# PEER row dots: broadcast rows on VectorE, or turned rows on TensorE with first-tile ownership

## The chip, the cores and the metric

One Trainium2 chip; the program runs on its 8 cores, each with 32 of the 256 tokens, and no core talks to another. The metric is the device time of one execution in microseconds (us), that of the slowest core. Engines: PE is TensorE, DVE is VectorE, ACT is ScalarE, POOL is GpSimd, SP is SyncE.

## The reference

One layer of a streaming encoder with d = 2048. The first part (RMSNorm, a combined projection, a gMLP group, latent attention, an output projection) ends in `x`; the change lies in the second part, product-key retrieval of single-neuron experts:

```
x = x + peer_ffn(rmsnorm(x, norm_ffn_g), w_q, subkeys, u_tab, v_tab)

def retrieve(xblk):                                   # peer_ffn, per block of tokens
    q = (xblk @ w_q).reshape(t, 8, 2, 128)
    s = einsum('thpd,hpnd->thpn', q, subkeys)         # 8 heads, 2 halves, 128 keys
    sv, si = top_k(s, 16)                             # then top 16 of the 16 x 16 sums
    experts = ...                                     # (t, 8, 16) of 16384 experts
    g = softmax(top_s)
    a = gelu(einsum('thkd,td->thk', u_tab[experts], xblk))
    return einsum('thk,thkd->td', g * a, v_tab[experts])
```

A core has 32 tokens x 8 heads x 16 = 4096 picks. A row of `u_tab` or `v_tab` is 2048 float32, 8 KB. Everything that reaches the output is float32, but for a bfloat16 split of the tokens named below.

## The kernel before, in words

**Everything up to the retrieval** streams weights (65.9 MB) through a ring of 14 slots of 1 MB, SP issuing the loads. The query projection w_pq has 16 slots (two halves of 4 heads); after each half come the key scores (`key_scores`), the two top-16 searches on DVE (`top_keys`, `top_pairs`, `expert_of_pairs`), and the index tile `idx` (L819).

**Tiles.** The 4096 picks are 32 tiles of 128: tile n has half n // 16 of the heads and the two tokens of pair n % 16, so a partition is one (token, head, k). A tile needs 128 gathered rows of u (1 MB) and of v (1 MB). POOL's loop (L386 to L423) issues the indirect gathers in the order of `GATHERS` (L81): u of tiles 0 to 16 (`LAG` = 17), then v0, u17, v1, u18 and so on, the last v's alone. There are `HOMES` = 17 places of 1 MB for them (the 14 slots and three others). Gather g >= 17 waits for `freed` of gather g - 17 (L401): the dots of a u tile, or the adds of a v tile.

**u, before.** For tile n, PE's `spread_tokens` (L1135) spreads the tile's two tokens over the partitions with four products (96 rows, 512 columns, bfloat16: x was split in three bfloat16 parts, `x_rows`, by DVE) into banks 4 to 7. DVE's `row_dots` (L789) multiplies the gathered rows with them and sums (two instructions of 128 x 1024 at L796). ACT applies Gelu (L534) and multiplies with the gates (L536).

**Ownership, before.** An expert may be picked in several tiles. `one_hots` and `tabulate` build a table of the last tile that has each expert (half 1 overrides half 0, L842); `look_up` (PE) and `look` (DVE) read it back in groups of 4 tiles, and `place_block` (DVE, L763) writes `idx_v`: an absent index (skipped by the bounds check) where another tile owns the expert. So u is loaded in full (L422), v for owners only (L419). ACT's L542 builds `shares`, PE's `spread_coefficients` (L1199) moves each pick's coefficient to its owner's tile and place, with the one-hot `hot_place` of DVE's `mark_places` (L830), and DVE's `collect` (L834) adds it to `coefs`.

**v.** PE's `add_rows` (L1208, products at L1215) multiplies `coefs` (32 tokens) with the 128 rows, four column groups of 512 columns side by side; it trails the dots by `LAG` tiles. The last two tiles come in pieces (`LAST_ORDER`), after which DVE adds the residual and three stores go out.

The order of each engine is that of its program text: the loop over tiles on PE begins at L1237 after `tabulate(1)` and `spread_gates(1)`.

Of the kernel before, what the change touches and what calls it, by code (L numbers as in the profile page):

```python
# [18 lines left out]
F32 = mybir.dt.float32  # L19
# [29 lines left out]
PARTS = 3  # L49
# [6 lines left out]
LAG = 17  # L56
# [4 lines left out]
BLOCKS = [(0, 4), (4, 16), (16, TILES)]  # L61
# [24 lines left out]
SHARE_BANKS = [3, 1]  # L86
GATE_BANKS = [2, 1]
LATE_LOOKS = {n: n - 1 for n in range(2, GROUP + 1)} | {n: n - 10 for n in range(14, 14 + GROUP)}

OUT_ORDER = list(range(HEADS, KD)) + list(range(HEADS))  # L90

# [18 lines left out]
GAIN_ROWS, N_GAIN_ROWS = spans([("ffn", QC), ("v", GW // QUADS), ("q", QK), ("kr", ROPE)])  # L110
# [5 lines left out]
def build(nc, d, out):  # L116
# [8 lines left out]
    with ctx:  # L125
# [40 lines left out]
        dot = sb("dot", [P, 2, TILES])  # L166
        dot_act = sb("dot_act", [P, TILES])
        coef = sb("coef", [P, 2, 2])
# [5 lines left out]
        idx_v = sb("idx_v", [P, TILES], U32)  # L174
# [32 lines left out]
        x_rest, x_rows, ht2, qs, qst = cut(xt, [((D,), F32), ((D,), BF16), ((KD, T), F32), ((2, NKEYS), F32), ((2, P), F32)])  # L207
# [6 lines left out]
        subkeys, pick_row, coefs = cut(ht, [((2 * HEADS, NKEYS), F32), ((PAIRS, 2, P // 2), BF16), ((TILES, T), F32)])  # L214
# [10 lines left out]
        def gain_row(name):  # L225
# [12 lines left out]
            "xn_ready x_copied x_rows_set x2_turned h2_out qs_out qs_turned qst_out sc_ready sc_out top_sub gate_exp picks_ready gates_ready picks_mm gates_mm gates_set "  # L238
            "idx_ready pick_row_set xb_ready dots acts coef_ready v_used y_ready y_sent dve_step pool_step "
            "mask_set x_quad_mm x_quad_out piece_used codes_set coefs_set hot_ready table_mm table_out turned_mm turned_out table_ready look_mm looked idx_v_ready tiles_hot "  # L240
            "token_gates_set first_dots coef_set places_hot shares_ready shares_mm").split()}
# [25 lines left out]
        def freed(n):  # L267

            if n < G0:
                return S["w_used"], n + 1  # L270
            what, tile = GATHERS[n - G0]
            return (S["dots"] if what == "u" else S["v_used"]), tile + 1
# [68 lines left out]
        def _(pool):  # L341
# [10 lines left out]
            for half in range(HALVES):  # L352
                ns, base = slice(half * PAIRS, (half + 1) * PAIRS), CODE0 + half * CODE_HALF
                G.iota(own_code[:, ns], [[CODE_STEP, PAIRS]], base=base, channel_multiplier=1, allow_small_or_imprecise_dtypes=True)
                ins = G.iota(tile_code[:, ns], [[CODE_STEP >> 7, PAIRS]], base=base >> 7, channel_multiplier=0, allow_small_or_imprecise_dtypes=True)
# [4 lines left out]
            pool.wait_ge(S["rows_set"], 2)  # L360
# [17 lines left out]
            pool.wait_ge(S["patterns_set"], 1)  # L378

            pool.wait_ge(S["w_used"], OUT0)  # L380
            G.tensor_tensor(pick_row, pattern("parity").unsqueeze(2).unsqueeze(1).to_broadcast((P, PAIRS, 2, P // 2)),
                            pattern("pair_of").unsqueeze(2).unsqueeze(3).to_broadcast((P, PAIRS, 2, P // 2)), ALU.mult).then_inc(S["pick_row_set"], 1)

            G.memset(coefs, 0.0).then_inc(S["coefs_set"], 1)

            for g, (what, tile) in enumerate(GATHERS):  # L386
                half, pair = divmod(tile, PAIRS)

                if what == "u":
                    pool.wait_ge(S["idx_ready"], half + 1)  # L390
                else:
                    pool.wait_ge(S["idx_v_ready"], 1 + [a <= tile < b for a, b in BLOCKS].index(True))

                if g < SLOTS:
                    pool.wait_ge(*freed(G0 + g - SLOTS))
                elif g == SLOTS + 1:
                    pool.wait_ge(S["x_rows_set"], 1)
                elif g == SLOTS + 2:
                    pool.wait_ge(S["sc_ready"], HALVES)
                elif g >= HOMES:  # L400
                    pool.wait_ge(*freed(G0 + g - HOMES))  # L401
# [16 lines left out]
                elif what == "v":  # L418
                    G.indirect_dma_start(home(G0 + g), None, d["peer_v"], bass.IndirectOffsetOnAxis(idx_v[:, tile:tile + 1], 0),  # L419
# [7 lines left out]
        def _(act):  # L427
# [11 lines left out]
            for m in range(2):  # L439
                A(gain_rows[:, m * QC:(m + 1) * QC], bank[4 + m], ACT.Copy).then_inc(S["rows_set"], 1)  # L440
# [66 lines left out]
            act.wait_ge(S["xn_ready"], 1)  # L507
# [23 lines left out]
            for n in range(TILES):  # L531
                act.wait_ge(S["first_dots"], n + 1)
                act.wait_ge(S["dots"], n + 1)
                A(dot_act[:, n:n + 1], dot[:, 1, n:n + 1], ACT.Gelu_apprx_tanh, bias=dot[:, 0, n:n + 1]).then_inc(S["acts"], 1)  # L534
                act.wait_ge(S["acts"], n + 1)
                A(coef[:, n % 2, :], token_gates[:, n, :], ACT.Copy, scale=dot_act[:, n:n + 1]).then_inc(S["coef_set"], 1)  # L536
                act.wait_ge(S["coef_set"], n + 1)
                act.wait_ge(S["tiles_hot"], 1 + [a <= n < b for a, b in BLOCKS].index(True))
                if n >= 2:
                    act.wait_ge(S["shares_mm"], n - 1)  # L540
                for a in range(2):
# [794 lines left out]
```

## Time and profile before

| | us |
|---|---|
| median of 3 runs (lowest, highest) | 401.18 (400.16, 402.87) |
| the profiled execution's own time | 400.87 |
| its span, slowest core (core 6) | 399.0 |
| the other cores' spans | 396.3 to 398.5 |
| PE busy | 291.4 |
| DVE busy | 185.5 |
| ACT busy | 72.5 |
| POOL busy | 75.8 |

The span is from the first to the last instruction of a core; the program's time has 1.9 us more around it. Busy times of engines overlap. The granted clock says at which of two levels TensorE ran: 1.00 is 2.4 GHz, 0.50 is 1.2 GHz. A float32 product of PE shows as two instructions, a transpose as one. All rows are of core 6.

### The profile page before, as it was taken

The numbers are of one execution on the slowest core, as the hardware profiler recorded it, in microseconds if no ns is written. First come the engines' busy times: TensorE is split into PE (matmuls) and PEld (weight loads), VectorE is DVE, ScalarE is ACT, GpSimd is POOL, SyncE is SP. The second block draws the span as 40 slices with busy tenths as digits, with TensorE's granted clock in tenths as the row PEclk, the third lists the DMA queues.
The fourth block names the chain that finished last, engine by engine and source line by source line (L and its number), as shares of the span: only waits on it lengthen the run. The fifth ranks groups of instructions, "written<-read, shape, count | busy, mean of one in ns | idle before, by whom it ended". The sixth has DMA issues, their size and how long they took to land. (4 is left out here: it accounts for less than half of the span.)

```text
span 399.0 us, 4540 instructions; the slowest of 8 cores (396.3 to 399.0 us)
## 1 busy us (share of the span) xinstructions
PE 291.4 (73%) x1657; PEld 112.1 (28%) x1657; DVE 185.5 (46%) x521; ACT 72.5 (18%) x197; POOL 75.8 (19%) x94
## 2 busy tenths in 40 slices
PE   1899779999997934648663476788878857575666
PEld 0345436346332201213222322323222212110002
DVE  1560035440004102373868889999989944500001
ACT  1400313222003000002003242334124322200000
POOL 2000020000004000000232227233137633240000
PEclk9999969998999876755686555555559975565556
DMA  7999999999999999999999999999999999999993
GB/s 220 316 334 325 334 333 330 338 331 330 336 332 335 347 334 333 338 345 331 328 344 322 333 342 339 335 338 333 324 334 330 332 335 339 333 338 328 337 313 129
DMA packets 15886, 129.76 MB, mean 325 GB/s; under 512 B 2364, under 2 KB 3004, under 8 KB 4032
## 3 DMA queue, kind: packets, MB, share of 16 engines
q1 hardware_dynamic: 6048, 65.93, 49.7%
q0 software_dynamic: 9520, 63.38, 47.3%
q8 instruction: 13, 0.21, 0.2%
q10 hardware_dynamic: 296, 0.16, 0.2%
q14 instruction: 9, 0.07, 0.1%
HBM read 132.93 MB, written 0.26 MB: 334 GB/s over the span
## 5 line engine op out<-in xcount | busy, mean ns | idle before, releaser
L796 DVE CUSTOM_DVE_ANT_0 ring<-ring,psum 128x1024 f32<-128x1024 f32 x56 | 66.0, 1216 | 18.9 <-DMA ring<-in_peer_u,idx 17.5
L1144 PE MATMUL psum<-xt,ht 96*128 96x512 bf16 x128 | 57.4, 553 | 17.9 <-DVE dot L796 16.1
L1215 PE MATMUL psum<-ring,ht 128*32 128x512 f32 x200 | 42.3, 931 | 18.1 <-DMA ring<-in_peer_v,idx_v 18.1
L422 POOL DMA_INDIRECT ring<-in_peer_u,idx x28 | 26.7, 953 | 117.8 <-DVE idx L819 70.9
L882 PE MATMUL psum<-ring,xt 128*32 128x256 f32 x256 | 25.3, 556 | 18.2 <-DMA ring<-in_w_pq 18.2
L1036 PE MATMUL psum<-ring,ht 128*128 128x512 f32 x64 | 32.9, 638 | 0.0
L419 POOL DMA_INDIRECT ring<-in_peer_v,idx_v x25 | 24.9, 995 | 26.3 <-DVE dot L796 14.8
L1144 PEld LDWEIGHTS psum<-xt,ht 96*128 96x128 bf16 x128 | 9.1, 111 | 61.7 <-DVE dot L796 55.5
L882 PE MATMUL psum<-ring,mixt 128*32 128x512 f32 x128 | 19.6, 752 | 8.1 <-DMA ring<-in_w_out 8.1
L914 PE MATMUL psum<-ring,ht 128*128 128x320 f32 x64 | 23.8, 499 | 0.0
L534 ACT ACTIVATE dot_act<-dot 128x1 f32<-128x1 f32 x32 | 9.4, 294 | 69.0 <-DVE dot L796 69.0
L1205 PEld LDWEIGHTS psum<-early 128*128 128x128 f32 x64 | 15.6, 278 | 19.6 <-issue 16.0
L559 DVE CUSTOM_DVE_ANT_0 sq<-sq 128x1024 f32<-128x1024 f32 x1 | 3.5, 3492 | 34.8 <-ACT sq L496 34.8
L1205 PE MATMUL psum<-early 128*128 128x64 f32 (+31 forms) x64 | 16.0, 340 | 4.8 <-DVE early L832 2.6
L882 PE MATMUL psum<-ring,ht 128*32 128x128 f32 (+1 forms) x256 | 17.5, 347 | 1.9 <-DVE ht L581 1.9
L882 PEld LDWEIGHTS psum<-ring,xt 128*32 128x32 f32 x256 | 10.0, 151 | 31.2 <-DMA ring<-in_w_pq 17.3
L542 ACT ACTIVATE early<-early,coef 128x32 f32<-128x32 f32 (+31 forms) x64 | 16.3, 302 | 13.0 <-DVE early L782 12.0
L865 DVE TENSOR_TENSOR x<-psum,x 128x512 f32<-128x512 f32 x1 | 0.7, 692 | 38.6 <-PE psum L1215 38.6
L1215 PEld LDWEIGHTS psum<-ring,ht 128*32 128x32 f32 x200 | 5.1, 131 | 38.2 <-issue 37.7
L1036 PEld LDWEIGHTS psum<-ring,ht 128*128 128x128 f32 x64 | 11.4, 198 | 13.6 <-issue 13.6
L914 PEld LDWEIGHTS psum<-ring,ht 128*128 128x128 f32 x64 | 11.8, 206 | 6.6 <-issue 4.3
L672 DVE TENSOR_TENSOR x<-psum,x_quad 128x512 f32<-128x512 f32 x1 | 0.7, 693 | 23.4 <-PE psum L882 23.4
(253 smaller groups left out, 335.4 us busy)
## 6 DMA issues: line engine op xcount, KB each, us to landing
ring<-in_w_z SPq DMA_DIRECT2D x8, 2048.0 KB, 29.1
ring<-in_w_out SPq DMA_DIRECT2D x8, 2048.0 KB, 19.7
ring<-in_w_pq SPq DMA_DIRECT2D x7, 2048.0 KB, 41.9
ring<-in_w_lat SPq DMA_DIRECT2D x4, 1664.0 KB, 22.6
ring<-in_w_uq SPq DMA_DIRECT2D x4, 768.0 KB, 34.6
xt<-in_xt SPq DMA_DIRECT2D x2, 1024.0 KB, 11.2
ring<-in_w_ukv SPq DMA_DIRECT2D x2, 1024.0 KB, 37.8
ring<-in_w_pq SPq DMA_DIRECT2D x2, 1024.0 KB, 39.8
```

The costliest lines, as they stand in the source:

```text
L419: G.indirect_dma_start(home(G0 + g), None, d["peer_v"], bass.IndirectOffsetOnAxis(idx_v[:, tile:tile + 1], 0), bounds_check=ABSENT - 1, oo ...
L422: G.indirect_dma_start(home(G0 + g), None, d["peer_u"], bass.IndirectOffsetOnAxis(idx[:, half, pair:pair + 1], 0)).then_inc(rows_in[g % HO ...
L534: A(dot_act[:, n:n + 1], dot[:, 1, n:n + 1], ACT.Gelu_apprx_tanh, bias=dot[:, 0, n:n + 1]).then_inc(S["acts"], 1)
L542: ins = A(shares[:, n % 2, n:TILES, a], hot_tile[:, n, n:TILES], ACT.Copy, scale=coef[:, n % 2, a:a + 1])
L559: return V.tensor_tensor_reduce(junk_, x, x, 1.0, 0.0, ALU.mult, ALU.add, st[:, cols])
L796: V.tensor_tensor_reduce(home(use)[:, cs], home(use)[:, cs], psum[:, 4 + 2 * a:6 + 2 * a, :].rearrange("p b n -> p (b n)"), 1.0, 0.0, ALU. ...
L882: ins = MM(psum[T * j:T * (j + 1), b, 0:width], stationary, moving[:, j * width:(j + 1) * width], start=first, stop=last)
L914: ins = MM(bank[1 + b][:, 0:KVC], ht[:, k, b * P:(b + 1) * P], w[:, a * LAT + Q_RANK:(a + 1) * LAT], start=k == 0, stop=k == KD - 1)
L1036: MM(bank[4 + m], ht[:, k, 0:P], w[:, GW + m * QC:GW + (m + 1) * QC], start=k == 0, stop=k == KD - 1)
L1144: ins = MM(bank[4 + j], pick_row[0:PARTS * T, n % PAIRS].rearrange("p a n -> p (a n)"), x_rows[0:PARTS * T, QC * j:QC * (j + 1)], start=Tr ...
L1205: MM(bank[SHARE_BANKS[n % 2]][:, 0:2 * (TILES - n)], hot_place[:, n % 2, :], shares[:, n % 2, n:TILES, :].rearrange("p r a -> p (r a)"), s ...
L1215: ins = MM(psum[T * j:T * (j + 1), 2, :], coefs[:, n, :], w[:, :, j, :], start=n == 0, stop=n == TILES - 3)
```

## The change

**Dots.** For each u tile n, PE now turns the 16 blocks of 128 x 128 (`turn_rows`, four at a time into bank 4 or 5), ACT or DVE copies each bank back over the rows (`keep_turned_rows`: ACT takes all four quarters of tiles 0 to 3, then the even ones), and PE multiplies the turned rows with all 32 tokens (`dot_rows`: per quarter four products of 128 columns in four column groups; the tokens are `ht2`, 32 columns, stationary). ACT copies the result (`keep_dots`), PE adds the four groups and turns it back (`add_dots`), ACT applies Gelu (`activate`). The products for `spread_tokens`, DVE's `row_dots`, the bfloat16 split (`copy_tokens` and five DVE passes), POOL's `pick_row` and memset, and ACT's L534 and L536 go.

**Ownership.** The codes descend, and half 0 overrides half 1, so the first tile owns. u of tiles 16 to 31 is gathered with the owners' index `idx_own`; u of tiles 0 to 15 in full; v for owners as before. The look-ups go in the order of tiles 16 to 31, then 0 to 15, two groups a slot in slots 0 to 3; blocks are placed in slots 0, 1 and 3.

**Coefficients.** The gates alone are spread, three tiles a slot in slots 5 to 15 (`spread_gate_shares`, one product for a tile of half 0, two for half 1, accumulated in banks 1 and 3), and DVE's `mix` multiplies them with the activations. `LAG` is 20: v0 is gathered after u19, and `add_rows(0)` comes in slot 20.

```diff
-LAG = 17
+LAG = 20
-BLOCKS = [(0, 4), (4, 16), (16, TILES)]
+BLOCKS = [(PAIRS, PAIRS + GROUP), (PAIRS + GROUP, TILES), (0, PAIRS)]
+LOOKS = [4, 5, 6, 7, 0, 1, 2, 3]
+LOOK_SLOTS = len(LOOKS) // 2
+SHARE_SLOT = LOOK_SLOTS + 1
+MIX_SLOT = SHARE_SLOT + 11
+EARLY = MIX_SLOT - 2
+TURN_BANKS = [4, 5]
+DOT_BANKS = [6, 7]
...
+def shared_in(slot):
+    first = 3 * (slot - SHARE_SLOT)
+    return [n if slot >= SHARE_SLOT and n < TILES else None for n in range(first, first + 3)]
+def looked_in(slot):
+    return [2 * slot, 2 * slot + 1, None] if slot < LOOK_SLOTS else [None] * 3
+def act_keeps(q):
+    return q // 4 < LOOK_SLOTS or q % 2 == 0
...
 # POOL
-                if what == "u":
-                    pool.wait_ge(S["idx_ready"], half + 1)
+                if what == "u" and half == 0:
+                    pool.wait_ge(S["idx_ready"], 1)
                 else:
-                    pool.wait_ge(S["idx_v_ready"], 1 + [a <= tile < b for a, b in BLOCKS].index(True))
+                    pool.wait_ge(S["idx_own_ready"], 1 + block_of(tile))
...
-                elif what == "v":
-                    G.indirect_dma_start(home(G0 + g), None, d["peer_v"], bass.IndirectOffsetOnAxis(idx_v[:, tile:tile + 1], 0),
+                elif what == "v" or half:
+                    G.indirect_dma_start(home(G0 + g), None, d["peer_v" if what == "v" else "peer_u"], bass.IndirectOffsetOnAxis(idx_own[:, tile:tile + 1], 0),
...
 # ACT
+            for slot in range(TILES + 2):
+                first, second, third = shared_in(slot)
+                share_gates(first)
+                keep_turned_rows(slot, 0)
+                share_gates(second)
+                keep_turned_rows(slot, 1)
+                if slot >= 2:
+                    activate(slot - 2)
+                share_gates(third)
+                keep_turned_rows(slot, 2)
+                keep_turned_rows(slot, 3)
+                if 1 <= slot <= TILES:
+                    keep_dots(slot - 1)
...
 # DVE
+            def mark_places(n):
+                if n >= 2:
+                    dve.wait_ge(S["shares_mm"], n - 1)
                 V.tensor_scalar(hot_place[:, n % 2, :], key_count[:, :], place[:, 1, n:n + 1], None, ALU.is_equal).then_inc(S["places_hot"], 1)
+            def keep_turned_rows(n, c):
+                q = 4 * n + c
+                if n < TILES and not act_keeps(q):
+                    dve.wait_ge(S["u_turned"], q + 1)
+                    V.tensor_copy(home(USE_OF["u", n])[:, c * QC:(c + 1) * QC], turn_bank(q)).then_inc(S["dve_kept"], 1)
+            for slot in range(TILES + 2):
+                mark_places(first)
+                keep_turned_rows(slot, 1)
+                mark_places(second)
+                mark_places(third)
+                if early is not None:
+                    look(early)
+                keep_turned_rows(slot, 3)
+                if late is not None:
+                    look(late)
+                if slot in (0, 1, LOOK_SLOTS - 1):
+                    place_block((0, 1, LOOK_SLOTS - 1).index(slot))
+                if slot == MIX_SLOT:
+                    dve.wait_ge(S["shares_mm"], TILES)
+                    mix(0, EARLY)
+                elif slot > MIX_SLOT:
+                    mix(slot - 3, slot - 2)
...
 # PE
+            def turn_rows(n, c):
+                use, q = USE_OF["u", n], 4 * n + c
+                if c == 0:
+                    pe.wait_ge(*landed(use))
+                if q >= len(TURN_BANKS):
+                    pe.wait_ge(*kept(q - len(TURN_BANKS)))
+                for j in range(QUADS):
+                    k = QUADS * c + j
+                    ins = turn(turn_bank(q)[:, j * P:(j + 1) * P], home(use)[:, k * P:(k + 1) * P], ident)
+                ins.then_inc(S["u_turned"], 1)
+            def dot_rows(n, c):
+                pe.wait_ge(*kept(4 * n + c))
+                for j in range(QUADS):
+                    k = QUADS * c + j
+                    ins = MM(psum[T * j:T * (j + 1), dot_bank(n), 0:P], ht2[:, k, :], rows[:, k * P:(k + 1) * P], start=c == 0, stop=c == 3)
+                if c == 3:
+                    ins.then_inc(S["u_dots"], 1)
...
+            for slot in range(TILES + 2):
+                turn_rows(slot, 0)
+                dot_rows(slot - 1, 0)
+                if slot >= 2:
+                    add_dots(slot - 2)
+                spread_gate_shares(first)
+                turn_rows(slot, 1)
+                dot_rows(slot - 1, 1)
+                spread_gate_shares(second)
+                if early is not None:
+                    look_up(early)
+                turn_rows(slot, 2)
+                dot_rows(slot - 1, 2)
+                spread_gate_shares(third)
+                turn_rows(slot, 3)
+                dot_rows(slot - 1, 3)
+                if late is not None:
+                    look_up(late)
+                if slot >= LAG:
+                    add_rows(slot - LAG)
```

## Rows read from the trace of the kernel before

**Rows 1.** The page: GB/s in 40 equal slices, the queues, the HBM line.
```profile
GB/s 220 316 334 325 334 333 330 338 331 330 336 332 335 347 334 333 338 345 331 328 344 322 333 342 339 335 338 333 324 334 330 332 335 339 333 338 328 337 313 129
...
q0 software_dynamic: 9520, 63.38, 47.3%
...
HBM read 132.93 MB, written 0.26 MB: 334 GB/s over the span
```

**Rows 2.** Timeline of DVE: the first dot, at the first landing.
```profile
207.30 1.22 DVE L796 CUSTOM_DVE_ANT_0 ring<-ring,psum 128x1024 f32<-128x1024 f32 x1 [3.54 <-DMA ring<-in_peer_u,idx]
```

**Rows 3.** Timeline of POOL: gathers issued on the landing of u3 and of u10.
```profile
217.66 1.10 POOL L422 DMA_INDIRECT ring<-in_peer_u,idx  x1 [2.58 <-DMA ring<-in_peer_u,idx]
...
239.32 0.94 POOL L422 DMA_INDIRECT sq<-in_peer_u,idx  x1 [2.01 <-DMA ring<-in_peer_u,idx]
```

**Rows 4.** Timeline of PE where its loop over tiles begins.
```profile
230.31 0.55 PE L1124 MATMUL psum<-patterns,picks 128*128 128x16 f32 x2
```

**Rows 5.** Timeline of PE: four transposes at 1.2 GHz, then four at 2.4 GHz.
```profile
53.31 1.12 PE L942 MATMUL psum<-patterns,early 128*128 128x128 f32 x4 [0.18 <-DVE early L603]
...
155.22 0.66 PE L1079 MATMUL psum<-patterns,x 128*128 128x128 f32 x4 [0.83 <-DVE x L672]
```

**Rows 6.** Groups by line: mean ns of one of these transposes.
```profile
L942 PE MATMUL psum<-patterns,early 128*128 128x128 f32 x4 | 1.1, 435 | 0.2 <-DVE early L603 0.2
...
L1079 PE MATMUL psum<-patterns,x 128*128 128x128 f32 x4 | 0.7, 286 | 0.8 <-DVE x L672 0.8
```

**Rows 7.** Timeline of PE: products of 128 columns; then a share product and an add of 512.
```profile
209.27 1.08 PE L1106 MATMUL psum<-ht,xt 128*32 128x128 f32 x16 [0.47 <-ACT xt L521]
...
326.56 0.44 PE L1205 MATMUL psum<-early 128*128 128x12 f32 x2
326.93 1.94 PE L1215 MATMUL psum<-ring,ht 128*32 128x512 f32 x8
```

**Rows 8.** Groups by line: weight loads of shares, bank copies, place mark, look-up.
```profile
L1205 PEld LDWEIGHTS psum<-early 128*128 128x128 f32 x64 | 15.6, 278 | 19.6 <-issue 16.0 <-ACT early L542 3.3
...
L832 DVE TENSOR_SCALAR early<-key_count,early 128x128 f32<-128x128 bf16 x32 | 9.3, 295 | 0.3
L758 DVE SCALAR_TENSOR_TENSOR sq<-key_count,early,psum 128x128 f32<-128x128 bf16 x32 | 9.2, 342 | 0.7 <-PE psum L1175 0.7
...
L637 DVE TENSOR_SCALAR early<-psum 128x512 f32<-128x512 f32 x1 | 0.7, 692 | 5.2 <-PE psum L990 5.2
...
L489 ACT ACTIVATE early<-psum 128x512 f32<-128x512 f32 x1 | 0.6, 597 | 2.1 <-PE psum L1016 2.1
```

**Rows 9.** Timeline of PE: a wait for ACT's copy of a bank.
```profile
212.95 0.38 PE L1159 MATMUL psum<-early 128*128 128x128 bf16 x4 [0.24 <-ACT early L513]
```

**Rows 10.** Timeline of DVE: a block placed, first and last instruction, 9 in all.
```profile
231.75 0.17 DVE L767 TENSOR_SCALAR early<-early 128x4 uint32<-128x4 uint32 x1
...
233.11 0.29 DVE L782 TENSOR_TENSOR early<-early,tile_code 128x128 f32<-128x128 f32 x1
```

**Rows 11.** Windows: stretch, busy us (x) of PE, PEld, DVE, ACT, POOL, granted clock, DMA.
```profile
250.00:260.00 10.00, 7.99 (x21) 3.24 (x22) 9.73 (x23) 3.88 (x14) 2.88 (x3) 0.50 0.98 334
...
300.00:320.00 20.00, 18.00 (x102) 5.13 (x102) 18.96 (x44) 8.32 (x31) 14.28 (x15) 1.00 1.00 330
```

**Rows 12.** Timeline of PE around the rise of the clock, and before its fall.
```profile
294.50 1.94 PE L1215 MATMUL psum<-ring,ht 128*32 128x512 f32 x8
296.37 1.57 PE L1144 MATMUL psum<-xt,ht 96*128 96x512 bf16 x4
...
298.01 1.07 PE L1215 MATMUL psum<-ring,ht 128*32 128x512 f32 x8
...
324.59 0.87 PE L1144 MATMUL psum<-xt,ht 96*128 96x512 bf16 x2 [3.48 <-DVE dot L796]
```

**Rows 13.** Groups by line: the dots on DVE that go, and their tokens on PE.
```profile
L796 DVE CUSTOM_DVE_ANT_0 ring<-ring,psum 128x1024 f32<-128x1024 f32 x56 | 66.0, 1216 | 18.9 <-DMA ring<-in_peer_u,idx 17.5 <-PE psum L1144 1.3
L1144 PE MATMUL psum<-xt,ht 96*128 96x512 bf16 x128 | 57.4, 553 | 17.9 <-DVE dot L796 16.1
```

More of the change, by code:

```diff
@@ L271, in freed, with kept, turn_bank, dot_bank @@
             what, tile = GATHERS[n - G0]
-            return (S["dots"] if what == "u" else S["v_used"]), tile + 1
+            return (S["u_dots"] if what == "u" else S["v_used"]), tile + 1
+        def kept(q):
+            return S["act_kept" if act_keeps(q) else "dve_kept"], sum(act_keeps(m) == act_keeps(q) for m in range(q + 1))
+        def turn_bank(q):
+            return bank[TURN_BANKS[q % len(TURN_BANKS)]]
+        def dot_bank(n):
+            return DOT_BANKS[n % len(DOT_BANKS)]
         def counted(eng, s):
@@ L438, in _ @@
             act.wait_ge(S["rows_spread"], 1)
-            for m in range(2):
-                A(gain_rows[:, m * QC:(m + 1) * QC], bank[4 + m], ACT.Copy).then_inc(S["rows_set"], 1)
+            A(gain_rows[:, :], bank[4], ACT.Copy).then_inc(S["rows_set"], 1)
             for c in range(4):
@@ L528, in _ @@
             keep_turned(1)
[L531 to L538, printed above, removed]
+            def keep_turned_rows(n, c):
+                q = 4 * n + c
+                if n < TILES and act_keeps(q):
+                    act.wait_ge(S["u_turned"], q + 1)
+                    A(home(USE_OF["u", n])[:, c * QC:(c + 1) * QC], turn_bank(q), ACT.Copy).then_inc(S["act_kept"], 1)
@@ new lines, in _ @@
+            keep_gates(1)
+            dve.wait_ge(S["table_out"], HALVES)
+            V.copy_predicated(table1, table.bitcast(mybir.dt.uint16), table).then_inc(S["table_ready"], 1)
+            for slot in range(TILES + 2):
+                first, second, third = shared_in(slot)
+                early, late, _ = looked_in(slot)
+                mark_places(first)
[14 more added lines that the diff above has]
+                    mix(slot - 3, slot - 2)
@@ L864, in _ @@
+            mix(TILES - 1, TILES)
             dve.wait_ge(S["v_used"], TILES - 2)
@@ L899, in _ @@
             pe.wait_ge(S["quarter_rows_in"], 16)
-            for m in range(3):
+            for m in range(2):
                 n = min(QC, N_ROWS - P - m * QC)
@@ L1233, in add_last_pieces @@
                     ins.then_inc(S["piece_used"], 1)
-            look_up(0)
             spread_gates(1)
-            for n in range(1, TILES):
-                spread_tokens(n)
-                if n in LATE_LOOKS:
-                    look_up(LATE_LOOKS[n])
-                if n >= 2:
-                    spread_coefficients(n - 2)
-                if n >= LAG:
-                    add_rows(n - LAG)
-            for n in range(TILES - LAG, TILES - 2):
+            pe.wait_ge(S["table_out"], 1)
+            for slot in range(TILES + 2):
+                first, second, third = shared_in(slot)
+                early, late, _ = looked_in(slot)
+                turn_rows(slot, 0)
[17 more added lines that the diff above has]
+                    add_rows(slot - LAG)
+            for n in range(TILES + 2 - LAG, TILES - 2):
                 add_rows(n)
-                if n < TILES - LAG + 2:
-                    spread_coefficients(n + LAG - 2)
             add_last_pieces()
```

199 lines of the change are left out of this document (80 added, 119 removed).

## The prediction

> **What bounds the kernel now.** I read the page's GB/s line first. It lies between 313 and 347 in every slice but the first and the last, so the DMA engines set the pace from the first weights to the last rows of v [rows 1]. The queue line says what the second half moves: 63.38 MB of gathered rows [rows 1]. Their pace shows at POOL: the gather that waits for u3 starts at 217.66, the one that waits for u10 at 239.32, so a full tile takes 21.66 / 7 = 3.09 us [rows 3]. u0 landed at 207.30 [rows 2], so gathered data began to flow at 204.2. The dots on DVE cost 2 x 1.22 us a tile and their tokens on PE 57.4 / 32 = 1.8 [rows 13], both under 3.09. Nothing the change removes from DVE, PE, ACT or POOL is on the path; what it can win is bytes, and what it can lose is a place for a gather to land in.
>
> **Bytes.** Of the 63.38 MB, u is 32 x 128 x 8192 B = 33.55 MB; the other 29.8 MB, 3640 rows at most, are v of owners. The slices are as flat where v has absent rows, so an absent row costs no time [rows 1]. Counted on the reference's own inputs, core 6 has 3618 different experts, 1911 of them in half 0. So u of half 1 shrinks from 2048 to 1707 rows: 341 rows, 2.79 MB, at 334 GB/s 8.4 us. v keeps its number. If the DMA stays the bound: 400.87 - 8.4 = 392.5 us. (All sums start from the profiled execution, 400.87; the median of the runs is 0.3 above it, which I ignore.) The shorter list of gain rows, the removed passes on DVE and POOL before the tiles and their PE products lie beside weight transfers: 0.
>
> **When must PE be done?** A gather needs the place of the 17th before it. u now frees a place only after its turned dots. With LAG 20, slots 0 to 19 free one place each; only from slot 20 on do two come free in a slot. The DMA's calendar, if never held up: 16 tiles of 3.09, 4 of 107 rows (2.58), then 8 pairs of v (119 rows, 2.88) and u (2.58): 204.2 + 49.4 + 10.3 + 43.7 = 307.6. The next gather takes u19's place, which is free when slot 20 has done `dot_rows(19)`. With about 1 us for POOL's issue [rows 3], slot 20 must be through by 306.5. PE enters the loop behind its product at 230.31 [rows 4], without the look-up before it, at about 229.8; table and gates come as before. So 21 slots have 76.7 us, 3.7 each.
>
> **What a slot costs PE.** Four transposes took 1.12 us at 1.2 GHz and 0.66 at 2.4 [rows 5]; less one transpose (0.435, 0.286) [rows 6], a third each: 0.23 and 0.12 us. Sixteen: 3.7 or 2.0. Eight products of 128 columns took 1.08 at 1.2 GHz, and an add of 512 columns 1.94 at 1.2 and 1.07 at 2.4 [rows 7, 12]; a fourth of the add without its tail is 0.43 or 0.21, for four products side by side. Four groups: 1.7 or 0.85. `add_dots`, as one share product, 0.5 or 0.23 [rows 7]. A slot is 5.9 us of work at 1.2 GHz, 3.1 at 2.4.
> The exchange over two banks hardly adds to this: turning 0.5, its tail 0.2, the copy 0.69 on DVE or 0.60 on ACT [rows 8], 0.24 until PE goes on [rows 9] are 1.6 us for two quarters, 3.1 to 3.2 a slot; I take 3.1. The trace has no such exchange: below, 2.8 (ACT's copies alone), above 4.3, if nothing of it overlaps with dots.
> - Slots 0 to 4 also carry look-ups. The second look-up of a slot waits for DVE's first (4 x 0.27 = 1.1, rows at 0.34 that overlap [rows 8]), which in slots 1 and 2 stands behind the second `look` of the slot before and `place_block` (231.75 to 233.40, 1.7 us [rows 10]): 1.1 + 1.7 + 1.1 and 0.9 of handing over, 4.8. Slot 4 has the block of slot 3 ahead of its bank copy: 4.6. Slot 0 at 1.2 GHz 4.6, slot 3 3.6. Sum 22.4.
> - Slots 5 to 15: 48 share products, bound by their weight loads (2 x 0.278 at 1.2 GHz [rows 8]); 0.5 each, or 0.23 at 2.4: 11.0 in all. In each of these slots DVE marks the second tile's places behind its bank copy of quarter 1, and PE stands at `spread_gate_shares(second)` for it: tail 0.2, copy 0.69, mark 0.30 [rows 8], handing over 0.2, less dots 0.2: 1.2. Behind PE stand the next turn, hence both copying engines. 11 x (3.1 + 1.2) + 11.0 = 58.3.
> - Slots 16 to 20: 5 x 3.1 + 0.85 for `add_rows(0)` = 16.4.
> At 2.4 GHz that is 97.1 us, slot 20 through at 326.9, 20.4 late. From slot 21 on a slot (4.0) frees two places for which the DMA needs 5.5, so nothing more is lost, and nothing is caught up, for the DMA had no reserve. 392.5 + 20.4 = 412.9, **413 us**. What sets the end here is PE in the first 21 slots, then the DMA.
>
> **Which clock?** In 250 to 260 PE was busy 8.0 of 10 us and stayed at 1.2 GHz; in 300 to 320 it was busy 18.0 of 20 at 2.4 [rows 11]. The clock rose behind an add and token products without a pause (294.50 to 298) and had fallen after 3.48 us of idling [rows 12]. The new loop is much denser on PE than 250 to 260, since PE is what is late, and has no pause over 1.2 us. I take 2.4 GHz from the first slots on. The transposes of the trace are groups of four [rows 5], too short to show whether a stretch made mostly of them raises the clock.
> The Trainium skill, page "TensorE: Matmul & The Clock Gate", Part 4 (PE-mode transpose), says that transposes do not engage the full clock, not counting as busy work. By it the last rival below would be the forecast, near 500 us; the page's own sentence is about bfloat16, and no run here shows it.
>
> **Rivals.**
> 1. *The DMA stays the bound: 392.5 us.* It needs 21 slots within 76.7 us. For it: pure PE work at 2.4 GHz is 21 x 3.1 + 11.0 + looks, about 78, only just over. Against it: DVE's queue order makes PE stand 11 times. If the mark waits (13.2) and half of the stalls around the look-ups (3) vanish, 20.4 falls to 4; the point is a mean slot of 3.7 us. Between it and the forecast lies 397 to 403, where gain and stalls cancel.
> 2. *The clock is mixed: about 440.* With slots 5 to 15 at 1.2 GHz: 11 x (5.9 + 0.8) + 24 = 97.7 instead of 58.3, slot 20 at 366.3, 59.8 late: 452. With half of them so, 432. For it: in these slots PE waits and loads weights, and it starts at 1.2 GHz [rows 11].
> 3. *1.2 GHz throughout: about 500.* Slots 0 to 4: 30.9; 5 to 15: 97.7; 16 to 20: 31.2; slot 20 at 389.6, 83 late. Slots 21 to 31 then take 5.9 + 1.7 = 7.6 for 5.5 us of DMA: 23 more. 392.5 + 83 + 23 = 499.
> 4. *Absent rows of u cost time as if loaded* (the saving does not come): 421. The flat GB/s line speaks against it; it is in the forecast's range.
>
> **How the numbers follow.** The forecast (403 to 428, ends from the exchange at 2.8 and from 4.3 in the five slots that have nothing else) 0.42; mixed clock 0.17; low clock 0.15; between (397 to 403) 0.12; DMA-bound 0.14. A measurement of this kernel can tell about 1%, 4 us, from no change. Faster by over 1% 0.14, within 1% 0.12, slower by over 1% 0.74. The range runs from 396, which leaves out most of rival 1, to 482, which takes in the mixed clock and leaves out most of the low one; the forecast's own range is 403 to 428.
>
> **What would show it.** DMA queue of gathers: 60.6 MB instead of 63.38 (wrong: the ownership step). GB/s: flat until about 290, then one to three slices clearly under 300 and POOL waiting for PE's products in 290 to 330 (if flat to the end: rival 1). PE line of turns in slots 16 to 20 every 3.1 us, in slots 5 to 15 every 5 to 6, with waits for DVE's marks of 1 us; the granted clock at 1.00 from about 240 on. If it is 0.50 there, rivals 2 or 3. DVE's dots (64 x 1.216 = 78 us) give way to 56 bank copies of 0.69, 39 us. The prediction is wrong at its root if slot 20 ends before 307.

## The result and the profile after

The changed kernel takes 436.45 us (median of four executions, 429.56 to 446.82) where the kernel before takes 401.3 in the same session. Two of the four, 437.21 and 446.82 us, count as slow executions, and ratios here leave such executions out: the other two give 1.078, 95% interval 1.063 to 1.092. It is slower, as forecast, but by 31 us (35 by the medians) and not by 12. The profiled execution is that of 437.21 us. The cores differ in it; three of the eight:

```profile
core 4: 419.8 us, clock 0.906
core 5: 435.3 us, clock 0.847
core 6: 423.1 us, clock 0.871
```

Seven cores end between 419.8 and 426.7 us, core 5 alone at 435.3, with the lowest clock. So there are two things to explain: why an ordinary core is late (core 6, which the prediction was made for), and what happened to core 5. The page first, of core 5: the granted clock and the HBM rate by slice, the queue of the gathers, the bytes in all.

```profile
PEclk9999889988998556666658999975556999999999
...
GB/s 234 331 321 340 337 339 331 341 323 334 339 337 337 337 333 337 340 340 332 328 337 338 328 340 296 192 165 84 93 90 144 198 245 324 320 322 337 340 411 197
...
q0 software_dynamic: 9520, 60.69, 41.1%
...
HBM read 132.93 MB, written 0.26 MB: 306 GB/s over the span
```

The gather queue moves 60.69 MB here; on core 6 it moves 60.66 instead of 63.38 [rows 1]: the saving is there, 2.72 MB. (The HBM line says 132.93 MB before and after, so it does not count the rows left out.) But the rate, flat before [rows 1], falls to 84 to 198 GB/s in slices 26 to 32, some 76 us. The DMA engines had too little work. Why, shows at POOL, whose gathers have to wait for a free home (core 6, its timeline; idle time and its releaser in brackets), and in the waits of core 6 (us in all, times, longest):

```profile
264.65 0.99 POOL L449 DMA_INDIRECT ring<-in_peer_v,idx_own  x1 [4.42 <-PE psum L1246]
270.06 0.99 POOL L449 DMA_INDIRECT ring<-in_peer_u,idx_own  x1 [4.42 <-PE psum L1246]
...
328.69 0.99 POOL L449 DMA_INDIRECT ring<-in_peer_v,idx_own  x1 [3.00 <-PE psum L1246]
332.69 0.99 POOL L449 DMA_INDIRECT ring<-in_peer_u,idx_own  x1 [3.00 <-PE psum L1246]
336.68 0.99 POOL L449 DMA_INDIRECT ring<-in_peer_v,idx_own  x1 [3.00 <-PE psum L1246]
337.97 0.99 POOL L449 DMA_INDIRECT ring<-in_peer_u,idx_own  x1 [0.30 <-issue]
```

```profile
POOL ring L449 <- PE psum L1246: 85.7, 24, 5.1
...
PE psum L1263 <- DVE early L873: 7.8, 11, 0.7
```

From 248 on one gather starts per slot, 5.4 us apart, later 6.1, then 4.0, released by the last dot group (L1246) of the slot; 85.7 us of waiting in 24 waits. The first pair of gathers, one straight behind the other, comes at 336.68: slot 20 is through. The prediction's calendar had this gather due at 307.6, 29.1 us earlier. The second view's other line is the forecast wait of the second share product behind DVE's mark: 11 times, 7.8 us in all.

A slot without shares or looks and one with shares, TensorE's timeline of core 6 (start, duration that overlaps with the next row, engine, line, operation):

```profile
320.70 0.41 PE L1253 MATMUL psum<-patterns,ht 128*128 128x32 f32 x2
320.95 0.63 PE L1233 MATMUL psum<-patterns,ring 128*128 128x128 f32 x4
321.51 0.42 PE L1246 MATMUL psum<-ht,xt 128*32 128x128 f32 x8
321.87 0.66 PE L1233 MATMUL psum<-patterns,ring 128*128 128x128 f32 x4
...
324.69 0.41 PE L1253 MATMUL psum<-patterns,ht 128*128 128x32 f32 x2
```

```profile
264.88 0.39 PE L1263 MATMUL psum<-early 128*128 128x32 f32 x2
265.11 0.63 PE L1233 MATMUL psum<-patterns,ring 128*128 128x128 f32 x4
265.67 0.43 PE L1246 MATMUL psum<-ring,xt 128*32 128x128 f32 x8
266.81 0.38 PE L1263 MATMUL psum<-early 128*128 128x32 f32 x2 [0.71 <-DVE early L873]
```

Start to start, a turned quarter takes 0.56 to 0.59 us, a group of dots 0.36, `add_dots` 0.25: 3.99 us a slot (320.70 to 324.69), with no idle time. In the share slot PE stands 0.71 us for the mark. The clock of both cores (windows: stretch, its length, busy us of PE, PEld, DVE, ACT and POOL with their instructions, granted clock, DMA share, GB/s; core 6, then core 5):

```profile
300.00:310.00 10.00, 8.57 (x105) 6.06 (x102) 3.17 (x9) 3.77 (x13) 0.99 (x1) 1.00 0.55 187
```

```profile
280.00:290.00 10.00, 8.58 (x98) 6.13 (x98) 3.05 (x8) 4.48 (x18) 1.97 (x2) 0.95 0.52 164
290.00:300.00 10.00, 9.52 (x66) 6.62 (x66) 1.96 (x5) 3.11 (x11) 0.98 (x1) 0.50 0.37 122
310.00:320.00 10.00, 9.52 (x66) 6.62 (x68) 1.97 (x5) 3.14 (x10) 0.98 (x1) 0.50 0.25 84
330.00:340.00 10.00, 10.00 (x111) 6.17 (x111) 3.29 (x5) 4.00 (x9) 1.97 (x2) 0.83 0.34 102
```

Core 6 does its share slots at 2.4 GHz. Core 5 falls to 1.2 GHz at 289 and comes back at 333, when its plain slots begin; its share slots take 10.0 us where core 6's take 6.1. Its slot 20 comes 17 us after core 6's, its end 12 us. Such falls are not peculiar to this execution: that of 435.70 us has cores 0 and 7 at a mean clock of 0.866 and 0.861, with the latest ends, 433.9 and 430.6.

### The profile page after: what moved, and what is told of

The parts are those of the page before. It is cut to its first block, busy times and chain, and to the rows that moved or that the text cites. A ratio compares the mean times of both kernels' runs of the same rounds, so it can differ in the third digit from the quotient of the medians.

```text
span 435.3 us, 7486 instructions; the slowest of 8 cores (419.8 to 435.3 us)
## 1 busy us (share of the span) xinstructions
PE 356.9 (82%) x3151; PEld 192.0 (44%) x3151; DVE 133.5 (31%) x429; ACT 109.4 (25%) x268; POOL 71.8 (16%) x92
## 3 DMA queue, kind: packets, MB, share of 16 engines
q0 software_dynamic: 9520, 60.69, 41.1%
HBM read 132.93 MB, written 0.26 MB: 306 GB/s over the span
## 4 chain that ended last, share of the span: by engine, by line
PE 63%; DMA 24%; DVE 10%; issue 1%; ACT 1%; POOLq 0%; POOL 0%; SPq 0%; DVEq 0%; ACTq 0%
DMA ring<-in_w_pq 17%; PE psum L1233 16%; PE psum L1246 9%; PE psum L1085 7%; PE psum L931 7%; PE psum L963 5%; PE psum L1263 4%; DMA ring<-in_peer_v,idx_last 3%; PE psum L1274 3%; DMA ring<-in_w_lat 3%; PE psum L1253 3%; PE psum L1011 2%; PE psum L1022 2%; DVE sq L809 2%; DVE ring L880 2%
## 5 line engine op out<-in xcount | busy, mean ns | idle before, releaser
L1233 PE MATMUL psum<-patterns,ring 128*128 128x128 f32 x432 | 74.6, 299 | 1.2 <-DVE ring L880 1.2
L1233 PEld LDWEIGHTS psum<-patterns,ring 128*128 128x128 f32 x432 | 53.4, 159 | 18.4 <-issue 16.6
L880 DVE COPY ring<-psum 128x512 f32<-128x512 f32 x46 | 31.8, 691 | 83.6 <-PE psum L1233 83.6
L565 ACT ACTIVATE ring<-psum 128x512 f32<-128x512 f32 x62 | 36.8, 596 | 53.6 <-PE psum L1233 53.4
L1246 PE MATMUL psum<-ring,xt 128*32 128x128 f32 x864 | 48.8, 302 | 0.0
L449 POOL DMA_INDIRECT ring<-in_peer_v,idx_own x26 | 25.7, 987 | 68.5 <-PE psum L1246 63.4
L1274 PE MATMUL psum<-ring,ht 128*32 128x512 f32 x208 | 25.7, 594 | 3.8 <-DMA ring<-in_peer_v,idx_own 3.8
L1263 PE MATMUL psum<-early 128*128 128x32 f32 x96 | 21.3, 340 | 6.9 <-DVE early L873 6.9
L1246 PEld LDWEIGHTS psum<-ring,xt 128*32 128x32 f32 x864 | 17.8, 112 | 20.4 <-issue 19.9
L931 PEld LDWEIGHTS psum<-ring,xt 128*32 128x32 f32 x256 | 10.3, 154 | 30.9 <-DMA ring<-in_w_pq 19.0
L578 ACT ACTIVATE early<-early,token_gates 128x16 f32<-128x16 f32 (+1 forms) x64 | 16.3, 309 | 2.0 <-PE psum L1263 2.0
```

The lines of the kernel that those rows point to most:

```text
L449: G.indirect_dma_start(home(G0 + g), None, d["peer_v" if what == "v" else "peer_u"], bass.IndirectOffsetOnAxis(idx_own[:, tile:tile + 1], ...
L565: A(home(USE_OF["u", n])[:, c * QC:(c + 1) * QC], turn_bank(q), ACT.Copy).then_inc(S["act_kept"], 1)
L578: ins = A(shares[:, n % 2, 0:many, a], hot_tile[:, n, 0:many], ACT.Copy, scale=token_gates[:, n, a:a + 1])
L880: V.tensor_copy(home(USE_OF["u", n])[:, c * QC:(c + 1) * QC], turn_bank(q)).then_inc(S["dve_kept"], 1)
L931: ins = MM(psum[T * j:T * (j + 1), b, 0:width], stationary, moving[:, j * width:(j + 1) * width], start=first, stop=last)
L1233: ins = turn(turn_bank(q)[:, j * P:(j + 1) * P], home(use)[:, k * P:(k + 1) * P], ident)
```

## Experiments

The chips of the sessions differ: the kernel before takes 396 us on some and 402 on another. So runs are compared within a session, or by the ratio. A slot with shares is a "share slot", one with turns and dots alone a "plain slot"; their lengths are from one `add_dots` to the next. The kernels of e2, e8, e9 and e13 leave dots out and are there for their time alone.

| run | median us | before there | ratio [95%] |
|---|---|---|---|
| e1_marks | 417.55 | 396.0 | 1.055 [1.050, 1.059] |
| e2_quarter | 432.53 | same | 1.090 [1.084, 1.096] |
| e3_all_u | 434.3 | same | 1.084 [1.077, 1.090] |
| e4_lag17 | 431.94 | same | 1.077 [1.072, 1.082] |
| a1_changed | 432.75 | 401.9 | 1.076 [1.071, 1.081] |
| e5_marks_lag17 | 416.91 | same | 1.036 [1.032, 1.041] |
| e6_ahead | 420.61 | same | 1.043 [1.038, 1.049] |
| e8_half_columns | 454.27 | same | 1.130 (of the medians) |
| e9_turn_products | 456.75 | 396.3 | 1.153 [1.149, 1.156] |
| e10_ahead19 | 412.64 | same | 1.043 [1.039, 1.047] |
| e11_bf16_shares | 404.21 | same | 1.019 [1.015, 1.023] |
| e12_lag17_all_u | 415.36 | same | 1.047 [1.045, 1.050] |
| e8_again | 442.58 | 396.1 | 1.116 [1.111, 1.122] |
| e13_quarter_products | 421.39 and 434.50 (two executions) | same | 1.064 and 1.097 |
| e5_again | 411.92 | same | 1.040 [1.033, 1.048] |
| e12_again | 414.75 | same | 1.047 [1.044, 1.051] |

**Marks first.** DVE marks all three tiles of a slot before its bank copy:

```diff
                 mark_places(first)
-                keep_turned_rows(slot, 1)
                 mark_places(second)
                 mark_places(third)
+                keep_turned_rows(slot, 1)
```

> DVE marks the places of all three tiles of a slot before it copies its bank. Theory A (PE is late in the slots before add_rows(0), and each us taken from them comes off the end until nothing is late): the 11 waits of 0.7 to 0.8 us at the second share product go, slots 5 to 15 shrink from 5.4 and 6.1 to about 4.65 and 5.35 us, slot 20 ends 8 us earlier, and an undisturbed core's span falls from 423 to 415. Theory B (the waits only cover the exchange over the two banks, which then waits in their place): slots stay within 0.3 us and the time stays.

Core 0's share slots went from 5.4 and 6.1 us (changed kernel) to 4.7 and 5.3, in eleven slots. Core 6 in 280 to 290:

```profile
280.00:290.00 10.00, 10.00 (x121) 7.23 (x121) 3.83 (x9) 5.01 (x18) 1.62 (x2) 1.00 0.57 193
```

PE is busy throughout, and after 248 us no core falls until the tail; all spans lie between 408.6 and 412.7. Eleven slots of 0.7 to 0.8 us less are some 8 us: so much one line of order cost the change on a core that keeps its clock. It goes with the falls too. Where the marks stand behind the copy and the dots are whole (the changed kernel twice, e3, e4), 12 of 18 executions have a core with a mean clock under 0.87; with the marks first and whole dots (e1, e5, e6, e10, e11, e12 and the repeats) 3 of 34 have, all in e12_lag17_all_u, and there three or four cores of one die together.

**Fewer dots.** Three of four dot products are left out, then, in another kernel, every product takes 64 of its 128 columns:

```diff
-                    ins = MM(psum[T * j:T * (j + 1), dot_bank(n), 0:P], ht2[:, k, :], rows[:, k * P:(k + 1) * P], ...
+                    ins = MM(psum[T * j:T * (j + 1), dot_bank(n), 0:P // 2], ht2[:, k, :], rows[:, k * P:k * P + P // 2], ...
```

> Left out: the dot products of quarters 0 to 2 of every u tile (12 of 16 products), so the dots are wrong; turns and bank copies stay. Theory A (a slot is PE work, 0.56 us a turned quarter and 0.36 a group of dot products): a plain slot falls from 3.97 to about 2.9 us if the exchange over two banks allows it, and the last us are lost no more to PE: 393 to 397 us. Theory B (the exchange turn, copy, turn is the bound, as the prediction had it): a plain slot stays at 3.1 or above. Clock: if transposes do not hold TensorE at 2.4 GHz, slots 16 to 19 fall to 1.2 GHz here, where they are nearly all of PE's work.

> Marks first, and each of the 16 dot products of a tile with 64 of its 128 columns of turned rows (the dots of rows 64 to 127 are left out, so the output is not the reference's). If the group of four dot products (0.36 us at 2.4 GHz) is bound by its stationary loads of 32 columns, the plain slot stays at 3.9 to 4.0 us; if by the moving columns, each group falls to about 0.2 us and the plain slot to the exchange's 3.3 us, as where 12 of 16 products were left out.

At 2.4 GHz the plain slot is 3.99 us with all dots, 3.56 with half the columns, 3.3 with a quarter of the products. In the last, PE waits for a bank copy, so the exchange with the copying engines binds (e2_quarter, core 6), and the 2.9 us and the 393 to 397 us of the expectation did not come. Beside it a group of 64 columns (e8_again, core 0):

```profile
327.61 0.63 PE L1233 MATMUL psum<-patterns,ring 128*128 128x128 f32 x4 [0.31 <-DVE ring L880]
```

```profile
307.89 0.32 PE L1246 MATMUL psum<-ring,xt 128*32 128x64 f32 x8
308.14 0.66 PE L1233 MATMUL psum<-patterns,ring 128*128 128x128 f32 x4
```

Half the columns save 0.11 us a group, and neither answer of the second expectation holds: the group costs 0.25 us for 64 columns and 0.36 for 128. Drawn as a straight line through these two, about 0.14 us would not depend on the columns (an estimate); what that part is, no run shows. Yet both kernels, with less for PE to do, were slow. In the second, seven of eight cores went to 1.2 GHz at 251 to 258 and stayed some 90 us. The eighth, which stayed at 2.4 GHz, had a span of 399.6 us beside 441 to 451 of the others.

**Does the kind of instruction matter to the clock?** First all turned blocks are made by an ordinary product with the unit matrix, on top of the 64-column dots; then, in a session with that kernel itself, one block in four (the diff shows the second):

```diff
-                    ins = turn(turn_bank(q)[:, j * P:(j + 1) * P], home(use)[:, k * P:(k + 1) * P], ident)
+                    to, rows = turn_bank(q)[:, j * P:(j + 1) * P], home(use)[:, k * P:(k + 1) * P]
+                    ins = MM(to, rows, ident, start=True, stop=True) if j == 0 else turn(to, rows, ident)
```

> The run with 64 of 128 columns in each dot product (on which seven of eight cores fell to 1.2 GHz at 251 to 257 us and stayed there for some 90 us, though TensorE was busy in 10.0 of every 10 us), with each turned row block made by an ordinary product with the unit matrix as the moving operand in place of the transpose instruction. The dots of rows 64 to 127 are left out as before. Theory T (transposes bear less on the clock than products do, and the dots' columns held it): no core stays at 1.2 GHz for more than 10 us after 257, the plain slot grows from 3.6 us to 4.2 to 4.9 (ordinary products of 128 columns take 0.21 us and more at 2.4 GHz against 0.14 to 0.15 of a turn), and the time falls from 454 us to 425 to 440. Rival N (the kind of instruction is nothing to the clock; shorter work in a share slot is what loses it): six cores or more fall again, share slots of 9 us and more, 470 us or more.

> Marks first and 64 of 128 columns in each dot product (the dots of rows 64 to 127 are left out), once more, beside the next one on the same chip. If the loss of the clock goes with the kernel: six cores or more at 1.2 GHz from 251 to 257 us for more than 60 us, 445 to 460 us. If it was the chip: no core for more than 10 us, about 400 us.

> The same with one block in four of each turn made by an ordinary product with the unit matrix, three by the transpose instruction as before (the dots of rows 64 to 127 are left out here too). A turned quarter of a tile takes 0.56 us at 2.4 GHz by transposes and 1.07 by products, so this adds 0.13 per quarter, 0.5 us per slot. Theory T (transposes bear less on the clock than products): at most two cores fall for more than 10 us, and though TensorE has more to do the time falls from 454 to 405 to 430 us. Rival N (the kind of instruction is nothing to the clock): as many cores fall as in e8_again, and the time is 1 to 5% longer than there.

Without transposes no core fell in the share slots (clock 0.898 to 0.922 over the spans, 1.00 from 246 us to the end of the loop; all 32 core spans of its four executions are at 0.898 or more), but a quarter's turn took 1.09 us instead of 0.56, the plain slot 5.6 instead of 3.56: my 4.2 to 4.9 and 425 to 440 us were wrong, the clock was right. Side by side on one chip, core 6 in the windows 250 to 260 and 300 to 310, with transposes alone:

```profile
250.00:260.00 10.00, 8.46 (x79) 6.31 (x72) 4.57 (x12) 3.90 (x14) 0.99 (x1) 0.67 0.97 333
300.00:310.00 10.00, 10.00 (x76) 7.50 (x74) 2.73 (x7) 3.60 (x12) 0.99 (x1) 0.50 0.35 117
```

and with one block in four as a product (the execution of 421.39 us):

```profile
250.00:260.00 10.00, 8.95 (x114) 6.94 (x114) 5.40 (x18) 4.97 (x17) 1.77 (x2) 1.00 0.97 332
300.00:310.00 10.00, 10.00 (x120) 8.11 (x119) 3.40 (x9) 5.14 (x18) 1.98 (x2) 1.00 0.50 146
```

PE is busy in both, 10.0 of 10. With transposes alone five of eight cores were at 1.2 GHz for some 90 us (spans 432.6 to 439.4; the undisturbed ones 391.6 to 401.9). With one block in four as a product none fell for more than about 10 us, and none in the share slots; all spans were 412.4 to 419.6, though each slot grew by 0.65 us. That is one of its two executions. In the other, 434.50 us, cores 0 to 3 had a mean clock of 0.806 to 0.811 and spans of 429.4 to 432.7, the other four 0.893 to 0.906 and 416.7 to 418.5; why, is open, for only the first was profiled. By mean clocks, 19 of 32 core spans of e8_again are under 0.82, 4 of 16 of this kernel, none of 32 without transposes. So the kind of instruction bears on the clock, as the step from e8 to all products shows; how much one block in four does is not shown by two executions. Nor do these runs tell whether it is fewer transposes or more ordinary products that counts, for each swap does both. The Trainium skill, page "TensorE: Matmul & The Clock Gate", Part 4 (PE-mode transpose), says that the full clock does not engage for transposes, which do not count as busy in the same way; these runs agree with its direction. It does not hold alone here: the loop of turns and dots did rise to 2.4 GHz at 231 to 234 us on all cores of the changed kernel, and where three of four dot products were gone, cores came back from 1.2 to 2.4 GHz in the plain slots, whose PE time is mostly turns.

**The calendar.** Lag 17 in place of 20 (the v sum starts three slots earlier, so does the second free home per slot), alone, and with the marks first:

```diff
-LAG = 20
+LAG = 17
```

> LAG 17 instead of 20: v0 is gathered after u16, and add_rows(0) comes in slot 17. Theory A (what counts is when the slot before the first double release ends, against the DMA's calendar): slot 17 ends at about 325 on core 6 against a calendar of 300, 25 us late instead of 30: 5 us faster than the changed kernel, about 418 undisturbed. Theory B (total PE work counts): no difference.

> The changed kernel itself, once more, beside the variants of this call on one chip, since the chips differ by 1 to 2% in what their DMA moves. Expected 430 to 445 us, ratio to the kernel before 1.07 to 1.10, plain slots (a tile's turn and dots without gate shares) of 3.9 to 4.0 us at 2.4 GHz.

> The marks ahead of VectorE's bank copy, and the sum of the v rows 17 slots behind the turn in place of 20. Theory of the calendar (the time past the floor is how late the slot is in which the first v tile's home comes free): both gains add, marks first took the time to 1.055 of before, the lag alone took 5 us or more, so 410 to 413 us where before is 396 (ratio 1.035 to 1.045). Rival (what is left is not lateness of a slot, but the work after the loop): the lag adds nothing to the marks, ratio 1.05 to 1.06.

Alone, the cores that kept their clock (2, 4, 5 and 7) ended at 408.8 to 415.6, where a kernel with lag 20 of the same session had 418.1 to 424.7 on such cores (e3_all_u; it also loads u in full, for which the last pair below gives 2.8 us): 8 us less on the mean, some 5 of them by the lag. Marks and lag together, with the changed kernel on the same chip: 432.75 to 416.91. The gains add: 1.036 is under the 1.05 to 1.06 of the rival. a1_changed shows the second phenomenon again: now cores 1 and 6 were at 1.2 GHz from 300 to 334 (spans 436.5 and 436.1, the others 419.6 to 425.9). Which cores fall changes from run to run.

**Two tiles ahead.** `turn_rows` of tiles 0 and 1 moves into PE's idle time before `tabulate(1)`, all later slots come two earlier; with lag 20, then 19:

```diff
             tabulate(0)
+            pe.wait_ge(S["table_out"], 1)
+            for m in range(6):
+                turn_rows(m // 4, m % 4)
             spread_picks(1)
+            for m in range(6, 4 * AHEAD):
+                turn_rows(m // 4, m % 4)
             tabulate(1)
```

> Marks first, and the first two u tiles turned 12 us earlier, in TensorE's idle time between the two halves' tables (210.5 to 220 us of core 6), so that every later slot comes two slots (some 8.6 us) earlier; lag 20 as in the change. Calendar theory: the end moves by as much as slot 20, 8 to 9 us from the 1.055 of marks first, so ratio 1.03 to 1.035. Rival (slots 0 to 3 are set by VectorE's looks and placements, not by TensorE): the looks come as late as before and the share slots with them, slot 20 moves by less than 3 us, ratio 1.045 to 1.055. Rival (rows of u not landed that early): TensorE waits at the first turns for the gather, and less than half is gained.

> Marks first, two u tiles turned ahead, and lag 19 in place of 20 (17 can't be: the sum needs the gate shares of the slots before). Calendar: slot 19 begins 3 us later than slot 17 did with lag 17, its deadline lies two gathers of 3.1 us later, so 3 to 4 us better than 1.036: ratio 1.025 to 1.03. Rival (the lag gains nothing once tiles are turned ahead): 1.04 to 1.045, as the run with lag 20.

Both missed: 1.043 twice. Slot 20 of core 6 began at 320.7; marks and lag 17 on that chip extrapolate to 326 (slot 17 at 314.0 and three plain slots), so 5 us were won and not 8 to 9, and against lag 17 the longer lag cost them back. In the second run cores 4 to 7 were at 1.2 GHz for 3 to 7 us, up to 247 to 249, in slots 4 to 6. On cores 4 to 6 TensorE had idled 3 to 5 us between 238 and 245 for ScalarE, whose own waits the trace puts down to "remote", 2 to 5 us, and whose cause I did not settle. Core 0, which had neither, ended at 399.6, core 5 at 410.8.

**Share products in bf16**, on top of that (the gates are rounded to bf16; the rows are of core 6):

```diff
-            ((TILES, TILES), F32), ((2, P), F32), ((2, TILES, 2), F32),
+            ((TILES, TILES), F32), ((2, P), BF16), ((2, TILES, 2), BF16),
```

> The same, with the marks and the gate shares held in bf16 (the gates are rounded to bf16, so the sum is less exact): TensorE's three to six products with one-hot marks in a share slot should fall from 0.23 us each towards 0.06, the share slot from 4.65 and 5.3 us to 4.0 to 4.3, eleven slots save 7 to 9 us, and the end moves by that: ratio 1.003 to 1.012. Rival (share slots are bound by the exchange with ScalarE, which makes the shares, not by TensorE's products): share slots stay above 4.5, ratio 1.02 or more. Rival (with less to do TensorE falls to 1.2 GHz in the share slots, as in both runs with smaller dots): 1.06 or more.

```profile
270.78 0.18 PE L1278 MATMUL psum<-early 128*128 128x32 bf16 x1
270.81 0.63 PE L1239 MATMUL psum<-patterns,ring 128*128 128x128 f32 x4
271.37 0.43 PE L1261 MATMUL psum<-ring,xt 128*32 128x128 f32 x8
```

A share product now takes 0.03 us from start to start instead of 0.23, all share slots 4.1 us. This is the cleanest test of the calendar: on core 0, slot 20 begins at 306.1 instead of 315.1, 9.0 us earlier, and the span ends at 390.1 instead of 399.6, 9.5 earlier; the time falls by 8.4. Here a microsecond of slot time before slot 20 is a microsecond of the end. The ratio, 1.019, stays above my 1.003 to 1.012, since the step it stands on (e10) had missed by as much. No version here beats the kernel before.

**Are the rows left out worth time?**

```diff
-                elif what == "v" or half:
+                elif what == "v":
```

> u of tiles 16 to 31 is loaded in full again, 2.8 MB more; everything else as changed. Theory A (DMA is the bound again from slot 20 on): the 12 tiles gathered from then on cost 12 x 0.5 = 6 us, those gathered before nothing: about 430 undisturbed, 6 more than the changed kernel. Theory B (PE sets the time to the end, so the saved bytes are worth nothing): no difference.

> Marks first and lag 17, with u of tiles 16 to 31 gathered in full (no rows left out; the output is the same). Theory L (bytes saved while TensorE is late are worth nothing; only those in the last stretch, in which the queue is never idle, count, about half of 2.79 MB, 4 us): ratio 1.04 to 1.05 where rows left out gave 1.036. Rival (the bytes count in full, 8.4 us): 1.055 to 1.06. Rival (they count for nothing): 1.033 to 1.039.

> Marks first and lag 17, with the rows of u left out, beside the next one on the same chip: 412 to 417 us.

> Marks first and lag 17, with u of tiles 16 to 31 gathered in full. Theory L (only bytes saved in the last stretch, in which the queue is never idle, count): 2 to 5 us more than e5_again. Rival (in full): 8 us more. Rival (for nothing): within 1 us.

On one chip, e12_again takes 414.75 us and e5_again 411.92: by the medians the rows left out are worth 2.8 us. The two overlap (414.06 to 416.51 and 410.08 to 415.4; ratios 1.044 to 1.051 and 1.033 to 1.048), so the worth may be nothing, but it is not 8.4. It fits the theory that a saved byte buys nothing while PE is late, and that only the gathers behind slot 17, where the DMA engines are busy throughout, pay for it (core 6 of e5_again: DMA share 0.55 in 280 to 310, 0.95 to 1.01 in 320 to 360). The first two runs had no partner on their chip (e3_all_u, expected at about 430 us on cores that keep their clock, had 418 to 425 on a chip that is 1.3% faster, which decides nothing), so the last two are the pair to read.

## Why the prediction was right and wrong

- *Bytes and the floor: the bytes right, their worth not.* 2.72 MB less, predicted 2.79. But the floor of 392.5 is shown by no run: the lateness covers most of the saving (e12_again). The earliest cores, core 0 of e11 (390.1) and of e8_again (391.6, with half the dot columns), ran on a chip on which the cores of the kernel before take 390 to 396.
- *The calendar: right but for 3 us.* Core 6 in microseconds: slot 20 through at 336.6 where 306.5 was needed, 30.1 late; 392.5 + 30.1 = 422.6. Its span is 423.1, or 425.0 with the 1.9 us around it. The rest, 2.4, is not accounted for. Strictly it is 3.4, for the prediction counted `add_rows(0)` into the due slot though the gather waits only for `dot_rows(19)`, which stands ahead of it: the gather itself was 29.1 late (336.68 against 307.6).
- *What a slot costs: the term that was mis-sized.* Slots 16 to 20: forecast 16.4, measured 4 x 4.0 + 4.85 = 20.8. Slots 5 to 15: forecast 58.3, measured 62.9 (253.8 to 316.7). Slots 0 to 4 with the loop's entry: 22.4 against 23.2 (229.71 to about 252.9). In all slot 20 came 9.7 us later than 326.9. The failed step is "What a slot costs PE": "Four groups: 1.7 or 0.85". I sized the group of four products by an add of 512 columns, divided by four [rows 7, 12], 0.21 us; it takes 0.36. The time of such a group doesn't scale down with the columns, as the 64-column run shows (0.25). The row of the dots' own shape was at hand: eight products of 128 columns in 1.08 us at 1.2 GHz [rows 7], 0.54 for four, where I took 0.43 and core 5 then needed 0.59. Turns, sized at 0.5 a quarter from [rows 5, 6], take 0.57. The forecast put PE's work and the exchange both at 3.1; PE's own work binds (3.99 without a pause), and the exchange alone gives 3.3, as e2_quarter shows. The errors in groups and turns make 0.9 us a slot, some 10 us over slots 5 to 15; that these slots came out only 4.6 us longer than forecast is luck, for the wait below was put 5.4 us too big and hid the rest.
- *The wait for DVE's mark: right in place and count, too big.* 11 waits of 0.71 us, forecast 1.2, partly because the dots and shares ahead of it take longer. e1_marks takes them away, and the slots fall by 0.7 to 0.8.
- *The clock: nearly right for seven cores, wrong for the one that sets the time.* It did rise in the first slots, at 231 to 234, as forecast, and on cores 1 to 3 and 7 it was lost again for only some microseconds. But core 5 lost it for 44 us in the share slots, which is the mixed clock of rival 2 on one core: 12 of the 24 us by which the profiled execution missed (437.2 against 413.0; 9.7 are slots, 2.4 the rest). In the execution of 429.56 us no core's mean clock is under 0.872, and the miss is 17. The prediction took the clock as one for all cores; the slowest core sets the time, so a fall that hits one core in eight counts in full. The Trainium skill's sentence on transposes ("TensorE: Matmul & The Clock Gate", Part 4), which I had priced only as a rival for the whole loop, points to such a fall; e8_again and e9 agree, but what took core 5's clock is not shown.
- *Slots from 21 on: no further loss, as forecast*; they take 4.85 us, not 4.0, and core 6's DMA share is 0.90 to 1.01 from 340 to 410.

What stays open: what starts a fall on one core and not on its neighbour (the share slots with marks first do not show it, with half the dot columns they do), and ScalarE's waits of 2 to 5 us at 240 to 250.

## To carry to other kernels

When an engine takes over work from another that had time to spare, work out the due time of its last slot (when must it give back the first buffer?) and size every product at its own shape: a quarter of the columns is not a quarter of the time, and an error of 0.9 us a slot was most of 10 us at the end. Put small producer operations (marks of 0.3 us) ahead of the long copies of their engine. And where a loop on TensorE is made mostly of transposes, look at the granted clock of every core, not of one. Ordinary products in place of transposes are worth a try: one block in four, at 0.65 us a slot more, kept the clock of all cores in one execution and of four in the other; all blocks kept it in four of four, but at a price larger than the gain.

## What was not expected of the hardware

- TensorE was busy in 10.0 of 10 us on all cores from 300 to 310, in e8_again and the traced e13 alike, yet five cores of the first ran at 1.2 GHz, for some 90 us, and three beside them at 2.4.
- Less work made the kernel slower: 64 of 128 columns in each dot, 454.27 us beside 432.75 for the changed kernel, on one chip, though the marks come first in it.
- An f32 turn of 128 x 128 by the transpose instruction takes 0.14 us at 2.4 GHz, by an ordinary product 0.27 (1.09 for four, eight records instead of four).
- The chips differ: the kernel before takes 396 us on two of them and 402 on a third; in the session of the main result it takes 401.
